# The first modulation of a transformer kernel, its prologue shared between TensorE and VectorE

### What does this kernel compute?

```python
c_act = jax.nn.silu(c)
mod = (c_act @ ada_w[layer] + ada_b[layer]).reshape(bsz, N_SUB, 3, D_MODEL)[:, :, :, None, :]

def modulate(t, sub):
    return rms_norm(t, norm_g[layer, sub]) * (1.0 + mod[:, sub, 1]) + mod[:, sub, 0]

h = modulate(x, 0)
x = x + HALF_STEP * (1.0 + mod[:, 0, 2]) * swiglu(h, ffn_w_gate[layer, 0], ffn_w_up[layer, 0], ffn_w_down[layer, 0])
```

### What does the change do?

The prologue becomes part of the first head (`FirstModulated`) in the one open program block. VectorE takes the first five of the eight blocks of each group. TensorE takes the other three with the activated condition (128x1) stationary and 512 weight columns moving, which gives a row of 512 numbers, and adds VectorE's part to that row with a matmul of ones. ScalarE copies the row out, and four matmuls turn it into columns. The residual is loaded before the weights, the scale groups before the shift groups, and the squares of the norm are formed while the weights arrive.

```diff
--- before.py
+++ after.py
@@ -209,6 +209,8 @@
     K.coef_done = K.count("coef_done")
     K.silu_done, K.gu_hi_done, K.gu_lo_done = K.count("silu_done"), K.count("gu_hi_done"), K.count("gu_lo_done")
     K.lent = {ssd: K.count(f"ssd_{ssd}_then_at_{at_}") for ssd, at_, _ in LENT}
+    K.inputs_loaded, K.x_loaded = K.sem("inputs_loaded"), K.sem("x_loaded")
+    K.ada_up_loaded = K.ada_loaded + [K.sem(f"ada_up_loaded{i}") for i in range(3)]
     K.tile0 = 0
     return K
 
@@ -459,8 +461,8 @@
                      self.K.dram["ada"][bass.ds(ADA_TILES * group + tile, 1)].rearrange("o p n -> p (o n)")).then_inc(self.K.ada_loaded[self.SLOT[tile]], 16)
 
     def first_loads(self, sp):
-        if self.K.ada_step.base:
-            sp.wait_ge(self.K.ada_step.sem, self.K.ada_step(0))
+        sp.wait_ge(self.K.ada_step.sem, self.K.ada_step(0))
+        sp.wait_ge(self.K.ada_mm.sem, self.K.ada_mm(0))
         for tile in range(2):
             self.fetch(sp, self.group, tile)
 
@@ -523,100 +525,6 @@
             c.base += n
 
 
-def first_block(K, first):
...
-        @block.sync
-        def _(sp):
-            sp.dma_start(K.cols[:], dram["cols"]).then_inc(loaded, 16)
-            sp.dma_start(K.consts[:], dram["consts"]).then_inc(loaded, 16)
-            for n, g in enumerate(range(ADA_UP_FRONT)):
-                sp.dma_start(ada[n][:], dram["ada"][ADA_TILES * g:ADA_TILES * (g + 1)].rearrange("t p n -> p t n")).then_inc(ada_loaded[n], 16)
-                if n == 1:
-                    sp.dma_start(K.x[:], dram["x"]).then_inc(x_loaded, 16)
-            for j in range(RING):
-                load_tile(K, sp, first[0], first[1], j, j, None)
-            sp.wait_ge(x_loaded, 16)
-
-        @block.scalar
-        def _(act):
-            act.wait_ge(loaded, 32)
-            nc.scalar.activation(K.c_act[:], K.cols[:, K.cols_at["c"][0]:K.cols_at["c"][0] + 16], ACT.Silu).then_inc(silu_done, 1)
-            nc.scalar.activation(tiny[:, 4:5], K.consts[:, 0:1], ACT.Copy).then_inc(K.hi_done.sem, PRIMED)
-            act.wait_ge(K.tile_mm.sem, PRIMED)
-            split_hi(K, act, first[1], 0, 0, 0)
-            act.wait_ge(x_loaded, 16)
-            for c in range(DC):
-                squares.by_act(act, K.x[:, c:c + 1, :], c, c % 2)
-
...
-            link = Chain(dve, step)
-            for n, g in enumerate(range(ADA_UP_FRONT)):
-                dve.wait_ge(ada_loaded[n], 16)
-                for k in range(2 * ADA_TILES):
-                    block_k = ada[n][:, k // 2, (k % 2) * S:(k % 2 + 1) * S]
-                    if k == 0:
-                        link(v.tensor_scalar(acc[:, n], block_k, K.c_act[:, k:k + 1], None, ALU.mult))
-                    else:
-                        link(v.scalar_tensor_tensor(acc[:, n], block_k, K.c_act[:, k:k + 1], acc[:, n], ALU.mult, ALU.add))
-            split_lo(K, dve, first[1], 0, 0, 0)
-            dve.wait_ge(reduced, n_up)
-            for n, g in enumerate(range(ADA_UP_FRONT)):
-                a = K.cols_at["ada_b"][0] + 4 * g
-                v.tensor_tensor(K.mods[:, 4 * g:4 * g + 4], mod_ps[:, 4 * n:4 * n + 4], K.cols[:, a:a + 4], ALU.add).then_inc(out, 1)
-            dve.wait_ge(out, n_up)
-
-        @block.tensor
-        def _(pe):
-            pe.wait_ge(loaded, 32)
-            for n in range(n_up):
-                pe.wait_ge(step.sem, 2 * ADA_TILES * (n + 1))
-                for m in range(4):
-                    last = nc.tensor.matmul(mod_ps[:, 4 * n + m:4 * n + m + 1], acc[:, n, m * P:(m + 1) * P],
-                                            K.ones[:, 0:1], start=True, stop=True)
-                last.then_inc(reduced, 1)
...
 
 class Squares:
 
 
@@ -741,10 +649,8 @@
     def dve(self, dve, second_weights):
         K, v = self.K, self.K.nc.vector
         dve.wait_ge(K.bank_free.sem, K.bank_free(0))
-        if K.ada_out.base > 1:
-            dve.wait_ge(K.ada_out.sem, K.ada_out(0))
-        if K.x_written.base:
-            dve.wait_ge(K.x_written.sem, K.x_written(0))
+        dve.wait_ge(K.ada_out.sem, K.ada_out(0))
+        dve.wait_ge(K.x_written.sem, K.x_written(0))
         v.scalar_tensor_tensor(K.gain[:], self.scale, 1.0, self.gain, ALU.add, ALU.mult).then_inc(K.x_written.sem, 1)
         self.rms_dve(dve)
         second_weights()
@@ -762,6 +668,189 @@
         self.K.x_written.base += 1
         for c in (self.K.scaled, self.K.h_hi_done, self.K.h_ready):
             c.base += DC
+
+
+class FirstModulated(Modulated):
+
+
+    OWN = 5
+    SCALE, SHIFT = (2, 3), (0, 1)
+    PIECES = [(2, 0, 3), (2, 3, 1), (3, 0, 3), (3, 3, 1), (0, 0, 3), (0, 3, 1), (1, 0, 3), (1, 3, 1)]
+    ROW_BANK, COLUMNS_BANK = (6, 7, 2, 3), (4, 0)
+
+    def __init__(self, K, gain, scale, shift, first):
+        K.sq_parts = None
+        super().__init__(K, gain, scale, shift)
+        self.first = first
+        n_up = ADA_UP_FRONT
+        GROUP_BYTES = ADA_TILES * 2 * S * 4
+        self.ada = [K.at(f"ada_up{n}", [P, ADA_TILES, 2 * S], F32, K.arena + n * GROUP_BYTES) for n in range(n_up)]
+        self.squares = Squares(K, "first", K.arena + n_up * GROUP_BYTES)
+        self.acc = K.at("ada_up_acc", [P, n_up, S], F32, K.arena + n_up * GROUP_BYTES + 3 * S * 4)
+        self.rows = K.at("ada_up_rows", [P, n_up, S], F32, K.arena + n_up * GROUP_BYTES + (3 + n_up) * S * 4)
+        self.tiny = K.at("prime", [P, 8], F32, K.arena + n_up * GROUP_BYTES + (3 + 2 * n_up) * S * 4)
+        self.steps = 0
+        self.begin()
+
+    def arrived(self, eng, group, tile):
+        K = self.K
+        n = next(i for i, (g, t, c) in enumerate(self.PIECES) if g == group and t <= tile < t + c)
+        eng.wait_ge(K.ada_up_loaded[n % 5], 16 * (n // 5 + 1))
+
+    def by_dve(self, dve, group):
+        K, v = self.K, self.K.nc.vector
+        self.arrived(dve, group, 0)
+        for k in range(self.OWN):
+            block = self.ada[group][:, k // 2, (k % 2) * S:(k % 2 + 1) * S]
+            if k == 0:
+                ins = v.tensor_scalar(self.acc[:, group], block, K.c_act[:, k:k + 1], None, ALU.mult)
+            else:
+                dve.wait_ge(K.ada_step.sem, self.steps)
+                ins = v.scalar_tensor_tensor(self.acc[:, group], block, K.c_act[:, k:k + 1], self.acc[:, group], ALU.mult, ALU.add)
+            ins.then_inc(K.ada_step.sem, 1)
+            self.steps += 1
+
+    def row_mm(self, pe, group):
+        K, mm = self.K, self.K.nc.tensor.matmul
+        row = K.ps[self.ROW_BANK[group]][0:1, :]
+        for k in range(self.OWN, 2 * ADA_TILES):
+            if k == self.OWN or k % 2 == 0:
+                self.arrived(pe, group, k // 2)
+            mm(row, K.c_act[:, k:k + 1], self.ada[group][:, k // 2, (k % 2) * S:(k % 2 + 1) * S], start=k == self.OWN, stop=False)
+        place = (*self.SCALE, *self.SHIFT).index(group)
+        pe.wait_ge(K.ada_step.sem, self.OWN * (place + 1))
+        mm(row, K.ones[:, 0:1], self.acc[:, group], start=False, stop=True).then_inc(K.ada_mm.sem, 1)
+
+    def row_act(self, act, group):
+        K = self.K
+        act.wait_ge(K.ada_mm.sem, {2: 1, 3: 2, 0: 4, 1: 5}[group])
+        K.nc.scalar.activation(self.rows[0:1, group, :], K.ps[self.ROW_BANK[group]][0:1, :], ACT.Copy).then_inc(K.ada_turned.sem, 1)
+
+    def columns(self, pe, bank, groups, copied):
+        K = self.K
+        for n, group in enumerate(groups):
+            pe.wait_ge(K.ada_turned.sem, copied + n)
+            for m in range(4):
+                last = K.nc.tensor.matmul(K.ps[bank][:, 4 * n + m:4 * n + m + 1], self.rows[0:1, group, m * P:(m + 1) * P], K.ones[0:1, 0:1],
+                                          start=n == 0 and m == 0, stop=True, skip_group_check=True)
+        last.then_inc(K.ada_mm.sem, 1)
+
+    def biased(self, dve, bank, group, n):
+        K = self.K
+        at = 4 * group
+        ada_b = K.cols_at["ada_b"][0] + at
+        dve.wait_ge(K.ada_mm.sem, n)
+        K.nc.vector.tensor_tensor(K.mods[:, at:at + 8], K.ps[bank][:, 0:8], K.cols[:, ada_b:ada_b + 8], ALU.add).then_inc(K.ada_out.sem, 1)
+
+    def begin(self):
+        K, nc, dram, tiny, squares = self.K, self.K.nc, self.K.dram, self.tiny, self.squares
+        K.sq_added.base = PRIMED
+        with one_block(K) as block:
+            @block.sync
+            def _(sp):
+                sp.dma_start(K.cols[:], dram["cols"]).then_inc(K.inputs_loaded, 16)
+                sp.dma_start(K.consts[:], dram["consts"]).then_inc(K.inputs_loaded, 16)
+                sp.dma_start(K.x[:], dram["x"]).then_inc(K.x_loaded, 16)
+                for n, (g, t, c) in enumerate(self.PIECES):
+                    if n == len(self.PIECES) - 1:
+                        for j in range(2):
+                            load_tile(K, sp, self.first[0], self.first[1], j, j, None)
+                    if n >= 5:
+                        sp.wait_ge(K.ada_up_loaded[n % 5], 16)
```

(105 more changed lines are left out.)

### Where does the old version spend its time?

One profiled execution on the slowest core, in us unless ns is written; L12 is line 12 of the kernel. 1 busy time (PEld: TensorE's weight loads), 2 busy tenths in 40 slices (PEclk: granted clock), 3 DMA queues, 4 the chain that ended last, 5 costly groups with the idle time before them and its releaser, 6 DMA issues. The chain is left out here.

```text
span 3623.2 us, 56221 instructions
## 1 busy us (share of the span) xinstructions
PE 3458.1 (95%) x22350; PEld 2805.1 (77%) x22350; DVE 1987.3 (55%) x2781; ACT 1188.1 (33%) x1733; POOL 365.1 (10%) x264
## 2 busy tenths in 40 slices
PE   5999999999999999998999999999989998999998
PEld 4888777878888788876688788877767887878886
DVE  6665566846664666464443433255666773454243
ACT  2222245433222322233242322233434543233231
POOL 1000003410000000010101000130103330010000
PEclk9999999999999999999999999999989998989999
DMA  5555322125564455421022223222210002223332
GB/s 221 196 187 189 118 76 76 49 97 186 185 205 152 161 189 201 159 85 48 1 99 97 86 96 108 89 78 87 61 40 6 8 6 66 93 64 99 93 98 70
DMA packets 103698, 382.71 MB, mean 106 GB/s; under 512 B 11360, under 2 KB 15072, under 8 KB 103136
## 3 DMA queue, kind: packets, MB, share of 16 engines
q1 hardware_dynamic: 103520, 380.15, 31.3%
HBM read 378.01 MB, written 2.10 MB: 105 GB/s over the span
## 5 line engine op out<-in xcount | busy, mean ns | idle before, releaser
L397 PE MATMUL bank<-h_hi,w_hi 128*128 128x512 f32 x2624 | 1034.8, 394 | 20.2 <-DVE w_lo L244 16.4
L399 PE MATMUL bank<-h_hi,w_lo 128*128 128x512 f32 x2624 | 1025.0, 391 | 0.0
L398 PE MATMUL bank<-h_lo,w_hi 128*128 128x512 f32 x2624 | 1024.9, 391 | 0.0
L244 DVE TENSOR_TENSOR w_lo<-w_raw,w_hi 128x1024 fp32r<-128x1024 f32 (+2 forms) x480 | 646.6, 1347 | 511.2 <-ACT w_hi L238 501.1
L238 ACT ACTIVATE w_hi<-w_raw 128x1024 fp32r<-128x1024 f32 (+2 forms) x480 | 526.6, 1097 | 371.6 <-PE bank L399 283.5
L397 PEld LDWEIGHTS bank<-h_hi,w_hi 128*128 128x128 f32 x2624 | 494.8, 189 | 138.2 <-DVE w_lo L244 22.7
L399 PEld LDWEIGHTS bank<-h_hi,w_lo 128*128 128x128 f32 x2624 | 494.4, 188 | 104.3
L398 PEld LDWEIGHTS bank<-h_lo,w_hi 128*128 128x128 f32 x2624 | 495.1, 189 | 103.0 <-issue 1.9
L397 PE MATMUL bank<-f_gu_hi,w_hi 128*128 128x512 f32 x704 | 279.4, 397 | 0.0
L399 PE MATMUL bank<-f_gu_hi,w_lo 128*128 128x512 f32 x704 | 279.1, 396 | 0.0
L398 PE MATMUL bank<-f_gu_lo,w_hi 128*128 128x512 f32 x704 | 279.1, 396 | 0.0
(11 more groups left out here) (603 smaller groups left out, 4595.4 us busy)
## 6 DMA issues: line engine op xcount, KB each, us to landing
ada_tiles<-in_ada SPq DMA_DIRECT2D x180, 512.0 KB, 4.3
w_raw<-in_gu SPq DMA_DIRECT2D x176, 512.0 KB, 4.4
w_raw<-in_dn SPq DMA_DIRECT2D x64, 704.0 KB, 4.2
w_raw<-in_w_ff SPq DMA_DIRECT2D x64, 512.0 KB, 3.6
w_raw<-in_w_hyb SPq DMA_DIRECT2D x36, 512.0 KB, 3.3
w_raw<-in_w_rkv SPq DMA_DIRECT2D x24, 512.0 KB, 3.6
w_raw<-in_w_attn SPq DMA_DIRECT2D x20, 512.0 KB, 3.6
ada_up<-in_ada SPq DMA_DIRECT2D x4, 2048.0 KB, 19.4
```

The lines of the kernel that those rows point to most:

```text
L244: K.nc.vector.tensor_tensor(K.w_lo[:, half, 0:kb * P], K.w_raw[:, slot, 0:kb * P], K.w_hi[:, half, 0:kb * P].bitcast(F32), ALU.subtract).t ...
L397: nc.tensor.matmul(K.ps[bank][:], wh, hi, start=start, stop=False)
L398: nc.tensor.matmul(K.ps[bank][:], wh, lo, start=False, stop=False)
L399: last_mm = nc.tensor.matmul(K.ps[bank][:], wl, hi, start=False, stop=stop)
```

### How long did it take before?

| what | value |
| --- | --- |
| time, median of 3 (lowest to highest) | 3623.62 us (3619.44 to 3626.28) |
| the profiled execution's own time | 3624.96 us |
| its span, mean granted clock | 3623.2 us, 0.973 |
| TensorE busy over the span | 3458.1 us (95%) |
| first matmul of the first projection (L374) starts | 55.79 us |
| DMA rate from 8 to 34 us, in slices of 2 us | 399 to 449 GB/s |
| matmuls of the norm's row (L689) | 51.94 to 54.02 us |

### What was expected?

Prologue bound before by 10 MB arriving, then VectorE; after, VectorE to 26.5 us, then TensorE's chain to 37.4, 45.9 and a first projection near 49: 6.5 us gained, mean put at 8, so 3615.6 us, range 3609 to 3620.

### Faster or slower?

Run time stayed within half a per cent, down by 0.21%.

The changed kernel takes 3615.99 us (median, 3612.57 to 3620.2), beside 3622.15 us (3619.44 to 3627.25) for the kernel before in the same session. The ratio is 0.9979, with a 95% interval from 0.9973 to 0.9985: 7.6 us less, between 5.4 and 9.8; the two medians lie 6.2 us apart. The profiled execution took 3616.3 us with a span of 3614.5.

The account below looks back on a forecast made before the run.

Parts of the forecast that it names:

- What bounds the gain: Whole kernel: only the first 55.79 us can change, since TensorE is busy almost without a break from there.
- The sum: TensorE's ordered chain after VectorE's 26.5 us: norm sums 3.6 us, root 0.5, row 2.1, scale columns 3.6, written as reaching 37.4.
- The scale groups: Prologue: VectorE, with GpSimd beside it, finishes its blocks of the scale groups near 26.5 us.
- The light matmuls: Prologue on TensorE: norm sums 3.6 us, row 2.1 and scale columns 3.6, as light matmuls did not raise the clock before.
- possible extra: First projection: its first pair of tiles gains another 2 us if TensorE is still at full clock there.
- The eight row matmuls of the shift: Prologue on TensorE: eight plain f32 matmuls over 512 columns, two at 1.7 us and six at 0.86, 8.5 us, to 45.9.
- its terms say 3.6 us: From the shift's rows to the first projection: copy 0.7 us, last columns 1.8, bias 0.3, first h_hi 0.8.
- One for one off the end: Whole kernel: whatever the first projection starts earlier comes off the total time in full; mean gain put at 8 us.
- The rival: Prologue: new matmuls at half clock, GpSimd slows VectorE longer, TensorE's chain ends at 55 us, 3624 us; no separate chance given.

### Why was the prediction right, and where it was wrong?

The prediction gave 3615.6 us with a range of 3609 to 3620; the changed kernel took 3615.99 us, 7.6 us less than before by the ratio (5.4 to 9.8). The range held and the direction was right. That the time came within 0.4 us of the forecast is luck in part: the first projection started 2 us earlier than forecast and gained another 1.8 us in its first tiles, but the time fell by less than the start.

**What bounds the gain.** It said that only the first 55.79 us can change, as TensorE is busy from there. That holds: of 40 slices of 90 us, the first is the only one in which TensorE's busy share differs on the page.

**The main cause.** The change moves the norm and the scale into the time of the loads and keeps TensorE at work on three of eight weight blocks. The third weight tile of the first projection, from which on all kernels do the same work, starts at 58.74 us instead of 69.39, and at 60.17 in a second trace. Both parts are needed: with all eight blocks on VectorE the ratio to before was 1.0006 (third tile at 70.15 us), with the residual loaded after the two scale groups it was 1.0006 as well (66.34 us), with both of these put back 1.0003 (71.00 us). The merged program block without its barrier brings nothing that shows without them (0.9994 to 1.0012).

**The sum.** The prediction's terms from 26.5 us (3.6, 0.5, 2.1 and 3.6) add up to 36.3, not to the 37.4 that it wrote. No term stands for the 1.1 us between, and all later figures carry it.

**The scale groups.** Predicted: done on VectorE near 26.5 us, the norm's sums at once. Measured: VectorE ends at 27.3 us, as GpSimd's additions stretch four of its steps to 6.65 us (3.12 without them), and the sums start at 29.84, because TensorE first has to finish the row matmuls of the second scale group, the last of them at 28.89. Those 2.6 us were not in the sum. VectorE's slowdown agrees with the Trainium skill, page "SBUF — State Buffer", section "Who interferes with whom", by which a VectorE instruction with two inputs in SBUF contends with a GpSimd instruction that reads SBUF.

**The light matmuls: the step that failed.** These are matmuls with a single output column or a small row. The prediction took sums, norm row and scale columns at the low clock, 9.8 us with the root, on the ground that "light matmuls did not raise that clock before". They took 5.8 us, most of it at the full clock, at which the first eight entries of the sums take 1.05 us, not 1.84. Light matmuls alone did not raise the clock in the kernel before; but in the changed kernel it rose at 28.1 us, under the row matmuls right ahead of them, and stayed full to 34.9. The run with all blocks on VectorE shows what this is worth. There TensorE has little beside light work, the whole prologue runs at the low pace, and of the 11.41 us by which its third tile is later than in the changed kernel 4.00 are the later start of the norm's sums, most of it VectorE's, and 7.4 are TensorE's clock: 4.0 in the light matmuls, 1.6 in the last columns, 1.8 in the first pair of tiles. The prediction had the first pair of tiles only as a possible extra. By these traces most of the worth of TensorE's share is this clock.

**The eight row matmuls of the shift.** Predicted 8.5 us, two at the low clock and six at the full one; measured 8.3 us (35.62 to 43.91), in the second trace 8.8. From there to the first projection its terms say 3.6 us and 3.05 passed, the last columns at the full clock. The start was put near 49 us (its own figures give 49.5) and was 46.96, in the second trace 48.37. The misses add up to the first trace: 3.3 us later by the sums' start, 4.0 earlier by the light matmuls, 1.1 by the slip in the sum, 0.8 by the rest.

**One for one off the end: not shown.** The prediction turned the earlier start into time one for one. The third tile starts 10.65 and 9.2 us earlier in the two traces; the time is 7.6 us shorter (5.4 to 9.8), and 0.998 (0.9971 to 0.999) in a second session, 7.2 us. One for one is neither shown nor ruled out. The work after the third tile is the same in every kernel here, yet it took between 3550.3 and 3557.5 us in their traces. The two traces of before had 3553.8 and 3553.6, the two of the changed kernel 3555.8 and 3552.6, so no later stage is seen to pay the difference back. Part of the gap can be the draw of the traced executions: the first one of the kernel before took 3624.96 us, beside a median of 3622.15 in that session, while those of the changed kernel, 3616.3 and 3614.59 us, lie at their medians of 3615.99 and 3614.31.

Two explanations stay open. On the new prologue's path TensorE's clock varies by execution: that it varies is shown (1.43 us between two traces of one kernel), by how much over many executions is not. Or early work of TensorE costs something later. The traces don't bear that out. The kernel before with 19 spare matmuls, whose results nobody reads, in the waits of its prologue was slower by 2.5 us, 0.76 of it in the prologue, but the interval (0.7 faster to 5.8 slower) allows for nothing as well, and its part after the third tile took 3553.8 us, as in the kernel before. The two longest such parts are 3557.3 us, in the kernel with both parts put back, which has no such early work, and 3557.5, in the changed kernel with spare matmuls; what these two share is a mean granted clock of 0.93 from 2600 to 3300 us, where all other traces have 0.94.

**The rival.** The case against had all new matmuls at half clock and TensorE's chain ending at 55 us, 3624 us. It did not come out so in any trace of the changed kernel, whose chain ended at 45.9 and 47.3 us. With 19 spare matmuls added to the changed kernel half of it came: low clock from 30.9 to 41.1 and from 48.0 to 54.8 us. The chain still ended at 47.8 us, but the third tile came at 63.44, and the gain was gone, with a ratio of 0.9995 (0.9986 to 1.0004).

### What carries over to other kernels?

When work in a prologue moves to TensorE, price it twice: for the time it frees on the other engine, and for the clock at which it leaves the light matmuls (those of one column or a short row) and the first heavy ones behind it. Ask what TensorE does in the microseconds right before each step; with the residual loaded after the scale groups, the norm and columns behind a wait of 12.72 us took 9.6 us instead of 5.8. A path that leads through TensorE between waits is not one number but a spread, and a single trace of it is one draw.

### What did the runs show of the hardware?

- The same light matmuls have two prices: the first eight entries of the norm's sums took 1.05 us in the changed kernel, with the row matmuls right before them, and 1.84 to 1.87 us in the kernel before, with all blocks on VectorE and with the late residual; the norm's row 1.16 or 2.08 us; sixteen entries of columns 1.94 or 3.57 us. These are the two levels of the granted clock, 2.4 and 1.2 GHz.
- Of two traces of the changed kernel one had the low clock from 24.7 to 28.1 and from 34.9 to 38.3 us, the other from 23.2 to 26.6 and from 33.4 to 40.3. The Trainium skill, page "TensorE: Matmul & The Clock Gate", section "What's actually happening", says that the monitor of this clock runs freely and is not reset when a kernel starts, so that the place of a change differs between executions. The traces of the changed kernel agree, with 1.43 us between the two in the third tile's start; the two of the kernel before don't show it, with the rise at 59.65 and 59.70 us.
- More work on TensorE made the prologue slower: in the changed kernel with 19 spare matmuls (38 entries) ahead and full clock from 10.4 to 30.9 us, the norm's row took 2.07 us instead of 1.16 and the first pair 14.56 instead of 11.78. One trace can't say how much of this was chance; the time, a median of 3622.56 us beside 3614.31 for the changed kernel without them, says that it wasn't only this execution.
- The clock column reads 1.00 for stretches ahead of the first recorded change. In the kernel before it says 1.00 from 0 to 59.7 us, while matmuls of 512 columns start 0.43 us apart until 59.3; the spacing is to be trusted there.
